# A prompt attention turn over two query heads of both key-value heads instead of four of one

## The chip, the cores and the metric

The kernel runs on one core of one Trainium2 chip. The metric is device time in microseconds (us) for one execution; the time before is the median of three runs. All data are 32-bit floats.

## The reference, cut to what matters

One inference step of a hybrid decoder layer for a prompt of 512 tokens and 8 samples of 8 tokens: one projection, a sliding-window attention group and an RWKV-7 group on its columns, an output projection, and a routed mixture of experts. The change touches the prompt's attention alone: 8 query heads in 2 groups (one per key-value head), head size 64, in banded blocks of 128 positions with a learned sink logit per query head.

```python
def window_attention_banded(q, k, v, sinks):          # H = 2 key-value heads, G = 4 query heads each
    ...
    kw = jnp.concatenate([jnp.concatenate([pad, kb[:, :-1]], 1), kb], axis=2)   # block before and own block
    vw = jnp.concatenate([jnp.concatenate([pad, vb[:, :-1]], 1), vb], axis=2)
    s = jnp.einsum("bnqhgd,bnkhd->bnhgqk", qb, kw).astype(F32) * ATT_SCALE
    ...
    p = sink_softmax(s, mask[None, :, None, None], sinks[:, :, None, None])
    o = jnp.einsum("bnhgqk,bnkhd->bnqhgd", p.astype(v.dtype), vw)
```

## The kernel before

The five engines run programs written out by hand, with a semaphore for each hand-over. The input projection goes through 20 column tiles of 128 columns (`project`, L754: eight products of 128x128 by 256 or 328 tokens for each half of the tokens). Tiles 0 to 7 are the small low-rank inputs, the queries, keys and values; tiles 8 to 19 belong to the RWKV group. While these last twelve tiles are projected, the attention runs beside them, one turn after another. A 32-bit product shows as two instructions on TensorE, so counts in the trace are twice those in the code.

The queries lie in `qT[128, 4, 512]`: partitions 0 to 63 hold the heads of key-value head 0, partitions 64 to 127 those of key-value head 1, and the middle index is the query head in its group. Keys (`kT`) are split over the partitions in the same way, and values (`Vt`) over the columns. There are nine turns n: n = 0 to 7 for the prompt (block n // 2, key-value head n % 2, its four query heads) and n = 8 for all samples. With k = ct - 8, the loop body for column tile ct issues on each engine:

- TensorE (L865 to L880): `project(ct)`; `pv(k-3)`, the value products (L836, L837); `scores(k)`, the score products (L801; L812 and L813 for the samples); `p_turn(k-2)`, eight transposes of the probabilities (L827); and in four of six bodies `head_sum` (L859, L861), column sums for the RWKV group.
- VectorE (L1819 to L1840): `mix(ct)` (L1707 to L1715), then `normalise(k-1)` (L1761 to L1763), `pt_copy(k-2)` (L1770, the second half of the transposed probabilities), `row_max(k)` (L1741 to L1754, mask, maximum, sink), and a part of the RWKV preparation: `prep_a` (L1781 to L1789) when k % 3 is 2, `prep_b` with a reciprocal of 576 elements (L1797) when k % 3 is 0, the rest of `prep_b` and `prep_c` when k % 3 is 1.
- ScalarE (L1469 to L1494): `scale_mix(ct)` (L1388, L1390), `pv_copy(k-3)` (L1441, from bank 5 to `mixA`), `pt_copy(k-2)` (L1432, the first half), `exps(k)` (L1425), and parts of the preparation (L1452 to L1467, the square roots L1456 and L1457).

Waits that matter here: `scores(n)` waits until `row_max(n-1)` has read banks 3 and 4. `p_turn(n)` waits for `normalise(n)` and for `pv_copy(n-1)`, since it writes bank 5. `pv(n)` waits for both copies of turn n. `head_sum(n)` waits for `mix` of its own column tile. `mix` waits for `scale_mix`, and each projected half waits until the third part before it has been read out of its bank. Banks 0 to 2 go round among projected halves and head sums, 3 and 4 hold scores, 5 and 6 the transposed probabilities, 5 also the value products, 7 the head sums.

Two other places use parts of the array: `lora` (L773) makes, in pairs, products over partitions 0 to 63 and 64 to 127 into different banks (its last four over all 128 partitions), and `out_proj` for the last token tile (L1165) alternates between two halves of the output columns, with 64 stationary columns each.

Of the kernel before, what the change touches and what calls it, by code (L numbers as in the profile page):

```python
# [9 lines left out]
ACT = mybir.ActivationFunctionType  # L10
# [5 lines left out]
P = 128  # L16
# [49 lines left out]
def load_count(nm, x):  # L66
# [13 lines left out]
MU, OMU, W0, A0, KK_, KA, RK, GNG, GNB, SINK, SINKD, RB, NPV = (  # L80
    0, 14, 28, 32, 36, 40, 44, 48, 52, 56, 64, 66, 82)
# [78 lines left out]
def hymba_step(nc, i_, o_):  # L160

    with ExitStack() as ctx:
# [35 lines left out]
        consts, par = v2(o_const, NCONST), v2(o_par, NPV)  # L198
        xT = v3(o_xt, KT, 584)
        mixA = v3(o_mixa, 4, NT)  # L200
# [6 lines left out]
        qT = v3(u, 4, NP_); u += 4 * NP_  # L207
        qTs = v4(u, NB, 4, TS); u += 4 * NS
        kT = v2(u, P + NP_); u += P + NP_
        kTs = v2(u, NS); u += NS  # L210
        vT = v2(u, NT); u += NT
        Vt = v3(u, 5, P); u += 5 * P
# [7 lines left out]
        PT = v3(u, 2, 512); u += 1024  # L220
# [108 lines left out]
        ps = ctx.enter_context(nc.psum_tensor("ps", [P, 8, 512], F32))  # L329
# [72 lines left out]
        def par_rows(p):  # L402
            return slice(64 * p, 64 * p + 64)
# [324 lines left out]
        def _(pe):  # L728
            mm = pe.matmul
# [64 lines left out]
            def scores(n):  # L794
                if n >= 1:
                    pe.wait_ge(sem("s_read"), n)
                if n < 8:
                    nb, kv = n // 2, n % 2
                    r = slice(kv * 64, kv * 64 + 64)
                    for g in range(4):  # L800
                        ins = mm(ps[:, 3 + g // 2, (g % 2) * 256:(g % 2) * 256 + 256],  # L801
                                 qT[r, g, nb * P:(nb + 1) * P], kT[r, nb * P:(nb + 2) * P], start=True, stop=True)
                else:
                    pe.wait_ge(sem("kv_tok"), 4)
                    for kv in range(2):
                        r = slice(kv * 64, kv * 64 + 64)
                        for b in range(NB):
                            q = qTs[r, b].rearrange("p g t -> p (g t)")
                            o = slice(32 * (b % 4), 32 * (b % 4) + 32)
                            c = (b // 4) * 192  # L810
                            tp = (kv * 64, 32 * (b % 4))
                            mm(ps[o, 3 + kv, c:c + P], q, kcT[r, b, :], start=True, stop=True)  # L812
                            ins = mm(ps[o, 3 + kv, c + P:c + 192], q, kTs[r, :], start=True, stop=True)  # L813
                ins.then_inc(sem("s_ps"), 1)
# [15 lines left out]
            def pv(n):  # L830
                pe.wait_ge(sem("pt_act"), n + 1)
                pe.wait_ge(sem("pt_dve"), n + 1)
                if n < 8:
                    nb, kv = n // 2, n % 2
                    r = slice(kv * 64, kv * 64 + 64)
                    mm(ps[r, 5, :], Vt[:, nb, r], PT[:, 0, :], start=True, stop=False)  # L836
                    ins = mm(ps[r, 5, :], Vt[:, nb + 1, r], PT[:, 1, :], start=False, stop=True)  # L837
                else:
                    for kv in range(2):
                        r = slice(kv * 64, kv * 64 + 64)  # L840
                        for b in range(NB):
                            c = (kv * 2 + b // 4) * P + 32 * (b % 4)
                            mm(ps[r, 5, b * 32:b * 32 + 32], vc[:, b, r], PT[:, 0, c:c + 32], start=True, stop=False)
                            ins = mm(ps[r, 5, b * 32:b * 32 + 32], Vs[0:NS, r], PT[0:NS, 1, c:c + 32],
                                     start=False, stop=True)
                ins.then_inc(sem("pv_ps"), 1)
# [18 lines left out]
            for ct in range(COLT):  # L865
# [5 lines left out]
                if ct >= RW0:  # L871
                    k = ct - RW0
# [369 lines left out]
            for k in range(5):  # L1242
                ins = mm(ps[:, RANKB, (k + 1) * E:6 * E].rearrange("p (i e) -> p i e", e=E), ONE,
                         CH[:, k:k + 1, :].to_broadcast([P, 5 - k, E]), start=False, stop=k == 4)
# [4 lines left out]
            for n in range(20):  # L1249
                k, i, h = n // 10, n // 2 % 5, n % 2  # L1250
                ins = mm(ps[0:CAP, 2, 0:NBLK], OH[:, 5 * k + i, 0:CAP], TI[:, 5 * k + i, h, :], start=n == 0, stop=n == 19)
# [112 lines left out]
        def _(act):  # L1364
# [69 lines left out]
            def pv_copy(n):  # L1434
                act.wait_ge(sem("pv_ps"), n + 1)
                if n == 0:
                    act.wait_ge(sem("rows_zero"), 16 * (BLOCKS - LATE + 2))
                if n < 8:
                    nb, kv = n // 2, n % 2
                    r = slice(kv * 64, kv * 64 + 64)  # L1440
                    ins = A(mixA[r, :, nb * P:(nb + 1) * P], ps[r, 5, :].rearrange("p (g t) -> p g t", g=4), ACT.Copy)  # L1441
                else:
                    src = ps[:, 5, 0:256].rearrange("p (b g t) -> p g b t", g=4, t=TS)
                    for g in range(4):
                        ins = A(mixA[:, g, NP_:NT].rearrange("p (b t) -> p b t", t=TS), src[:, g], ACT.Copy)
                T.up(ins, "pv_evac")
# [241 lines left out]
        def _(dve):  # L1688
# [40 lines left out]
            def row_max(n):  # L1729
                dve.wait_ge(sem("s_ps"), n + 1)  # L1730
                if n == 0:
                    dve.wait_ge(sem("ld_const"), 16)
                if n >= 2:
                    dve.wait_ge(sem("pt_ps"), 2 * (n - 1))
                w = 256 if n < 8 else 192
                Sn = Sb[:, n % 2, 0:4 * w].rearrange("p (g w) -> p g w", g=4)
                st = att_st[:, n % 2]
                if n < 8:
                    nb, kv = n // 2, n % 2
                    m = C("band")[:, 256 * (nb > 0):256 * (nb > 0) + 256].unsqueeze(1).to_broadcast([P, 4, 256])  # L1740
                    T.link(TT(Sn, ps[:, 3:5, :].rearrange("p a (g w) -> p (a g) w", g=2), m, ALU.add), "s_read")  # L1741
                    sink = par[:, SINK + 4 * kv:SINK + 4 * kv + 4]
                else:
                    dm = C("bandd").rearrange("p (b w) -> p b w", w=192)
                    for kv in range(2):
                        ins = TT(Sn[:, 2 * kv:2 * kv + 2, :],
                                 ps[:, 3 + kv, 0:384].rearrange("p (b w) -> p b w", w=192), dm, ALU.add)
                    T.link(ins, "s_read")
                    sink = par[:, SINKD:SINKD + 2].unsqueeze(2).to_broadcast([P, 2, 2])
                T.link(dve.tensor_reduce(st[:, 0, :], Sn, AX, ALU.max), "dve_step")  # L1750
                f = (lambda a: a) if n < 8 else (lambda a: a.rearrange("p (k b) -> p k b", k=2))
                T.link(TT(f(st[:, 0, :]), f(st[:, 0, :]), sink, ALU.max), "dve_step")
                T.link(TSc(st[:, 1, :], st[:, 0, :], -1.0, None, ALU.mult), "dve_step")
                T.up(TT(f(st[:, 2, :]), sink, f(st[:, 1, :]), ALU.add), "s_max")  # L1754
# [550 lines left out]
```

## Time and profile before

| what | us |
|---|---|
| median of three runs (879.76 to 886.33) | 879.77 |
| span of the profiled execution | 880.0 |
| TensorE busy | 774.0 |
| VectorE busy | 365.5 |
| ScalarE busy | 181.5 |

The span runs from the first to the last instruction of one execution. PE is TensorE's products, PEld its weight loads, DVE is VectorE, ACT ScalarE, POOL GpSimd, SP SyncE. In rows of the timeline, `ps` is the accumulator memory and `arena` the one large tensor in which nearly everything lies; the text in brackets is the idle time of the engine before the row and what ended it.

### The profile page before, as it was taken

What the parts mean: (1) busy time and instruction counts of PE and PEld (TensorE: products, weight loads), DVE (VectorE), ACT (ScalarE), POOL (GpSimd) and SP (SyncE); (2) the same over time, 40 slices, a digit from 0 to 9 for tenths busy, and PEclk for the clock granted to TensorE, in tenths of its full rate; (3) what the DMA queues carried; (4) which work ended last, traced back from release to release, by engine and by line L of the source; (5) the groups of instructions that cost most, each with busy time, mean ns of one, the idle gap of its engine ahead of it and who ended that gap; (6) DMA issues with size and microseconds to landing.
All of it is one profiled execution on the core that took longest, in us unless ns stands there. A gap on an engine that the chain in (4) does not pass through costs nothing.

```text
span 880.0 us, 15637 instructions
## 1 busy us (share of the span) xinstructions
PE 774.0 (88%) x6843; PEld 474.5 (54%) x6843; DVE 365.5 (42%) x684; ACT 181.5 (21%) x396; POOL 69.9 (8%) x84
## 2 busy tenths in 40 slices
PE   4999999999999789987899971999999999999830
PEld 3767776657689679974644541444334433443210
DVE  1100257878644765635774458300000000000976
ACT  1222135354232222241310010111111111111200
POOL 0040000000000000004150001000000000103230
PEclk8999999999979999999999975999999999999975
DMA  9484111000070000000049711799889999999872
GB/s 310 142 306 171 58 49 48 25 1 1 1 230 4 2 16 4 4 3 1 1 147 411 294 36 48 265 430 363 330 339 425 426 418 340 424 404 389 339 244 120
DMA packets 36314, 166.52 MB, mean 189 GB/s; under 512 B 13572, under 2 KB 16132, under 8 KB 29844
## 3 DMA queue, kind: packets, MB, share of 16 engines
q1 hardware_dynamic: 26432, 130.33, 38.7%
q0 software_dynamic: 7280, 25.96, 8.1%
q10 hardware_dynamic: 2532, 9.21, 2.6%
q8 instruction: 55, 0.90, 0.4%
q14 instruction: 15, 0.12, 0.1%
HBM read 143.65 MB, written 21.87 MB: 188 GB/s over the span
## 4 chain that ended last, share of the span: by engine, by line
PE 75%; DVE 11%; DMA 6%; ACT 3%; issue 3%; POOL 1%; POOLq 0%; ACTq 0%; SPq 0%; DVEq 0%
PE ps L1285 18%; PE ps L754 16%; PE ps L1308 9%; PE ps L1165 7%; PE ps L963 2%; PE ps L947 2%; DMA arena<-expert_rows,smalli 2%; PE ps L981 2%; PE ps L935 1%; PE ps L1271 1%; PE ps L801 1%; DVE arena L1797 1%; DMA expert_rows<-arena 1%; PE ps L910 1%; PE ps L773 1%
## 5 line engine op out<-in xcount | busy, mean ns | idle before, releaser
L1285 PE MATMUL ps<-arena 128*32 128x512 f32 (+2 forms) x800 | 183.1, 595 | 1.9 <-issue 1.0
L754 PE MATMUL ps<-arena 128*128 128x256 f32 (+1 forms) x640 | 163.8, 414 | 0.6 <-ACT arena L1377 0.6
L754 PEld LDWEIGHTS ps<-arena 128*128 128x128 f32 x640 | 120.9, 191 | 35.6 <-ACT arena L1377 0.8
L1285 PEld LDWEIGHTS ps<-arena 128*32 128x32 f32 (+2 forms) x800 | 67.8, 139 | 108.2 <-issue 106.9
L1308 PE MATMUL ps<-arena 128*32 128x512 f32 (+2 forms) x400 | 93.3, 602 | 6.2 <-ACT arena L1627 6.2
L2188 DVE TENSOR_TENSOR arena<-arena,ps 128x512 f32<-128x512 f32 x13 | 8.9, 687 | 159.4 <-PE ps L1285 159.4
L1308 PEld LDWEIGHTS ps<-arena 128*32 128x32 f32 (+2 forms) x400 | 33.5, 140 | 57.3 <-issue 50.9
L1165 PE MATMUL ps<-arena 128*128 128x512 f32 (+1 forms) x160 | 62.9, 594 | 0.0
L1165 PEld LDWEIGHTS ps<-arena 128*128 128x128 f32 (+1 forms) x160 | 26.0, 178 | 33.0 <-issue 32.4
L2194 DVE COPY arena<-ps 128x512 f32<-128x512 f32 x13 | 9.0, 690 | 64.0 <-PE ps L1308 64.0
L632 POOL DMA_INDIRECT arena<-x_rows,smalli x13 | 12.3, 948 | 289.7 <-PE ps L1271 206.5
L963 PE MATMUL ps<-arena 64*64 64x64 f32 x672 | 28.7, 220 | 4.7 <-DVE arena L1887 4.5
L615 POOL TENSOR_TENSOR arena<-arena 128x512 f32<-128x512 f32 x4 | 4.5, 1126 | 354.3 <-ACT arena L1552 354.3
L1614 ACT ACTIVATE arena<-ps 128x512 f32<-128x512 f32 x13 | 7.8, 597 | 107.7 <-PE ps L1271 107.7
L947 PE MATMUL ps<-arena 64*64 64x64 f32 x672 | 28.2, 219 | 0.0
L1522 ACT ACTIVATE arena<-ps 128x256 f32<-128x256 f32 (+1 forms) x44 | 16.5, 375 | 56.3 <-PE ps L947 56.3
L963 PEld LDWEIGHTS ps<-arena 64*64 64x64 f32 x672 | 24.7, 134 | 5.8 <-DVE arena L1887 5.7
L1425 ACT ACTIVATE arena<-arena,att_st 128x256 f32<-128x256 f32 (+1 forms) x36 | 17.6, 492 | 35.3 <-DVE att_st L1754 35.3
L947 PEld LDWEIGHTS ps<-arena 64*64 64x64 f32 x672 | 24.6, 135 | 0.1
L1719 DVE COPY arena<-ps 128x512 f32<-128x512 f32 x1 | 0.7, 693 | 57.3 <-PE ps L782 57.3
L1627 ACT ACTIVATE arena<-ps 128x512 f32<-128x512 f32 x13 | 7.8, 597 | 78.2 <-PE ps L1294 75.0
L1621 ACT ACTIVATE arena<-ps 128x512 f32<-128x512 f32 x13 | 7.8, 597 | 74.0 <-PE ps L1285 74.0
(350 smaller groups left out, 1030.0 us busy)
## 6 DMA issues: line engine op xcount, KB each, us to landing
arena<-in_w_gate SPq DMA_DIRECT2D x16, 2048.0 KB, 10.6
arena<-in_w_up SPq DMA_DIRECT2D x16, 2048.0 KB, 13.5
arena<-in_w_down SPq DMA_DIRECT2D x16, 2048.0 KB, 17.4
arena<-in_win SPq DMA_DIRECT2D x20, 512.0 KB, 3.6
expert_rows<-arena POOLq DMA_DIRECT2D x15, 512.0 KB, 11.9
expert_rows<-arena ACTq DMA_DIRECT2D x10, 512.0 KB, 10.0
arena<-in_wo SPq DMA_DIRECT2D x1, 4096.0 KB, 12.6
arena<-in_x_prompt ACTq DMA_DIRECT2D x4, 512.0 KB, 7.4
```

What stands on the lines that cost most here:

```text
L632: pool.indirect_dma_start(out=xg[0:CAP, e % 2, :], out_offset=None, in_=x1d[:, :], in_offset=bass.IndirectOffsetOnAxis(ap=idx_i[0:CAP, e:e ...
L754: ins = mm(ps[:, bank_of[part, ct], 0:n], ring[:, ct % RING, k, :], xT[:, k, lo:lo + n], start=k == 0, stop=k == KT - 1)
L947: ins = mm(ps[r, bank, c], X[g][r, c], ident[r, r], start=True, stop=True)
L963: ins = mm(ps[r, 4 + g, c], BG[g][r, s * P + 64:(s + 1) * P], X[g][r, c], start=True, stop=True)
L981: ins = mm(ps[r, 6 + g, c], XT[g][r, c], W1[g][r, c], start=True, stop=True)
L1165: ins = mm(half, m, wo[:, k, h * 512:(h + 1) * 512], start=k == 0, stop=k == KT - 1)
L1285: ins = mm(ps[lo:hi, bank, :], xgT[b % 2][:, k, lo:hi], W[place(nm, x)][:, k, :], start=k == 0, stop=k == KT - 1)
L1308: ins = mm(ps[lo:hi, 5 + h, :], hT[b % 2][:, k, lo:hi], WD[x % 3][:, k, h * 512:(h + 1) * 512], start=k == 0, stop=k == FT - 1)
L1425: A(Sn[:, g, :], Sn[:, g, :], ACT.Exp, bias=st[:, 1, g:g + 1], accum_out=st[:, 3, g:g + 1])
L1522: T.up(A(XT[g][:, 0:W], ps[:, bank, 0:W], ACT.Copy), "xt2_ev")
L2188: T.up(TT(hh[0:R_, b % 2, :], sg[0:R_, b % 2, :], ps[0:R_, 3, :], ALU.mult), "h_ready")
L2194: T.up(dve.tensor_copy(yst[0:R_, b % 2, 512:D], ps[0:R_, 6, :]), "y_dve")
```

## The change

A prompt turn n still belongs to block n // 2, but takes two query heads (2 * (n % 2) and the next) of both key-value heads. The score products of the two key-value heads alternate between partitions 0 to 63 and 64 to 127 and write banks 3 and 4; before, all four of a turn used the same partitions. The value products are four of 128x64 by 128x256, alternating between the two halves of the output partitions of bank 5; before, there were two of 128x64 by 128x512 into one half. The copy out of bank 5 has 128 partitions by 256 elements instead of 64 by 512. The sinks of the four heads are picked with a stride. Turn 8 (the samples) and everything else is as before.

```diff
--- before.py
+++ after.py
@@ -795,11 +795,12 @@
                 if n >= 1:
                     pe.wait_ge(sem("s_read"), n)
                 if n < 8:
-                    nb, kv = n // 2, n % 2
-                    r = slice(kv * 64, kv * 64 + 64)
-                    for g in range(4):
-                        ins = mm(ps[:, 3 + g // 2, (g % 2) * 256:(g % 2) * 256 + 256],
-                                 qT[r, g, nb * P:(nb + 1) * P], kT[r, nb * P:(nb + 2) * P], start=True, stop=True)
+                    nb, pair = n // 2, n % 2
+                    for g in range(2):
+                        for kv in range(2):
+                            r = par_rows(kv)
+                            ins = mm(ps[:, 3 + kv, g * 256:g * 256 + 256], qT[r, 2 * pair + g, nb * P:(nb + 1) * P],
+                                     kT[r, nb * P:(nb + 2) * P], start=True, stop=True)
                 else:
                     pe.wait_ge(sem("kv_tok"), 4)
                     for kv in range(2):
@@ -831,10 +832,10 @@
                 pe.wait_ge(sem("pt_act"), n + 1)
                 pe.wait_ge(sem("pt_dve"), n + 1)
                 if n < 8:
-                    nb, kv = n // 2, n % 2
-                    r = slice(kv * 64, kv * 64 + 64)
-                    mm(ps[r, 5, :], Vt[:, nb, r], PT[:, 0, :], start=True, stop=False)
-                    ins = mm(ps[r, 5, :], Vt[:, nb + 1, r], PT[:, 1, :], start=False, stop=True)
+                    for kb in range(2):
+                        for kv in range(2):
+                            ins = mm(ps[par_rows(kv), 5, 0:256], Vt[:, n // 2 + kb, par_rows(kv)],
+                                     PT[:, kb, kv * 256:kv * 256 + 256], start=kb == 0, stop=kb == 1)
                 else:
                     for kv in range(2):
                         r = slice(kv * 64, kv * 64 + 64)
@@ -1436,9 +1437,9 @@
                 if n == 0:
                     act.wait_ge(sem("rows_zero"), 16 * (BLOCKS - LATE + 2))
                 if n < 8:
-                    nb, kv = n // 2, n % 2
-                    r = slice(kv * 64, kv * 64 + 64)
-                    ins = A(mixA[r, :, nb * P:(nb + 1) * P], ps[r, 5, :].rearrange("p (g t) -> p g t", g=4), ACT.Copy)
+                    nb, pair = n // 2, n % 2
+                    ins = A(mixA[:, 2 * pair:2 * pair + 2, nb * P:(nb + 1) * P],
+                            ps[:, 5, 0:256].rearrange("p (g t) -> p g t", g=2), ACT.Copy)
                 else:
                     src = ps[:, 5, 0:256].rearrange("p (b g t) -> p g b t", g=4, t=TS)
                     for g in range(4):
@@ -1736,10 +1737,10 @@
                 Sn = Sb[:, n % 2, 0:4 * w].rearrange("p (g w) -> p g w", g=4)
                 st = att_st[:, n % 2]
                 if n < 8:
-                    nb, kv = n // 2, n % 2
+                    nb, pair = n // 2, n % 2
                     m = C("band")[:, 256 * (nb > 0):256 * (nb > 0) + 256].unsqueeze(1).to_broadcast([P, 4, 256])
                     T.link(TT(Sn, ps[:, 3:5, :].rearrange("p a (g w) -> p (a g) w", g=2), m, ALU.add), "s_read")
-                    sink = par[:, SINK + 4 * kv:SINK + 4 * kv + 4]
+                    sink = par[:, SINK:SINK + 8].rearrange("p (k g) -> p k g", k=2)[:, :, 2 * pair:2 * pair + 2]
                 else:
                     dm = C("bandd").rearrange("p (b w) -> p b w", w=192)
                     for kv in range(2):
@@ -1748,7 +1749,7 @@
                     T.link(ins, "s_read")
                     sink = par[:, SINKD:SINKD + 2].unsqueeze(2).to_broadcast([P, 2, 2])
                 T.link(dve.tensor_reduce(st[:, 0, :], Sn, AX, ALU.max), "dve_step")
-                f = (lambda a: a) if n < 8 else (lambda a: a.rearrange("p (k b) -> p k b", k=2))
+                f = lambda a: a.rearrange("p (k b) -> p k b", k=2)
                 T.link(TT(f(st[:, 0, :]), f(st[:, 0, :]), sink, ALU.max), "dve_step")
                 T.link(TSc(st[:, 1, :], st[:, 0, :], -1.0, None, ALU.mult), "dve_step")
                 T.up(TT(f(st[:, 2, :]), sink, f(st[:, 1, :]), ALU.add), "s_max")
```

## Rows read from the trace of the kernel before

**Rows 1.** The page, part 1: busy time, share, instructions.

```profile
PE 774.0 (88%) x6843; PEld 474.5 (54%) x6843; DVE 365.5 (42%) x684; ACT 181.5 (21%) x396; POOL 69.9 (8%) x84
```

**Rows 2.** Windows, two stretches: length, busy time of each engine, TensorE's clock, DMA.

```profile
core 0: us, PE busy (x) PEld busy (x) DVE busy (x) ACT busy (x) POOL busy (x), PEclk, DMA share, GB/s
154.00:168.00 14.00, 12.71 (x52) 8.46 (x52) 12.87 (x28) 5.48 (x14) 0.00 (x0) 1.00 0.10 32
168.00:184.00 16.00, 16.00 (x72) 11.05 (x71) 11.87 (x21) 7.21 (x19) 0.00 (x0) 1.00 0.02 7
```

**Rows 3.** Chain of waits, 90 to 270 us: shares by line; start, length, piece.

```profile
by line: PE ps L754 42.3%; PE ps L801 6.4%; DVE arena L1797 4.2%; PE ps L827 4.1%; issue 3.1%; PE ps L836 2.8%; ACT arena L1425 2.8%; PE ps L843 2.5%; PE ps L844 2.5%; PE ps L837 2.4%; PE ps L859 2.2%; PE ps L910 2.0%; DVE att_st L1750 1.9%
...
149.78 3.77 DVE arena L1797
```

**Rows 4.** Timeline, TensorE, one step: start, length, line, names, shapes, count.

```profile
136.44 1.07 PE L836 MATMUL ps<-arena 128*64 128x512 f32 x2
...
138.30 1.99 PE L801 MATMUL ps<-arena 64*128 64x256 f32 x8
140.22 1.09 PE L827 MATMUL ps<-arena 128*128 128x128 f32 x8
```

**Rows 5.** Timeline, TensorE: L773 with 64 and with 128 rows.

```profile
37.24 1.30 PE L773 MATMUL ps<-arena 64*128 64x512 f32 x8
38.47 8.14 PE L754 MATMUL ps<-arena 128*128 128x256 f32 x32
...
74.33 2.27 PE L773 MATMUL ps<-arena 128*128 128x512 f32 x8
76.44 8.09 PE L754 MATMUL ps<-arena 128*128 128x256 f32 x32
```

**Rows 6.** Timeline, TensorE: L1165 with 64 stationary columns, and what follows.

```profile
505.46 7.09 PE L1165 MATMUL ps<-arena 128*64 128x512 f32 x32
512.48 0.77 PE L1210 MATMUL ps<-arena 128*128 128x128 f32 x5
```

**Rows 7.** Timeline, VectorE: L1770 of steps 2, 3, 4 (with L1763), 5, 6, 8.

```profile
128.67 0.69 DVE L1770 COPY arena<-ps 128x512 f32<-128x512 f32 x1 [0.16 <-PE ps L827]
...
141.35 0.69 DVE L1770 COPY arena<-ps 128x512 f32<-128x512 f32 x1 [1.33 <-PE ps L827]
...
156.54 1.23 DVE L1763 TENSOR_TENSOR arena<-arena,att_st 128x1024 f32<-128x1024 f32 x1
...
157.68 0.69 DVE L1770 COPY arena<-ps 128x512 f32<-128x512 f32 x1
...
170.41 0.69 DVE L1770 COPY arena<-ps 128x512 f32<-128x512 f32 x1 [2.02 <-PE ps L827]
...
183.09 0.69 DVE L1770 COPY arena<-ps 128x512 f32<-128x512 f32 x1 [1.33 <-PE ps L827]
...
211.62 0.69 DVE L1770 COPY arena<-ps 128x512 f32<-128x512 f32 x1 [1.50 <-PE ps L827]
```

**Rows 8.** Timeline, TensorE: the head sum of step 4.

```profile
156.37 1.10 PE L859 MATMUL ps<-arena 128*128 128x512 f32 x2 [1.29 <-DVE arena L1712]
```

**Rows 9.** Timeline, step 10: ScalarE's copy, transposes; then durations (min/median/max ns) of L1405.

```profile
234.02 0.59 ACT L1441 ACTIVATE arena<-ps 64x512 f32<-64x512 f32 x1 [1.33 <-PE ps L837]
234.76 1.06 PE L827 MATMUL ps<-arena 128*128 128x128 f32 x8 [0.77 <-ACT arena L1441]
...
L1405 ACT ACTIVATE arena<-ps x6: 385/385/386, 42.2 to 90.2; 128x256 f32<-128x256 f32 x6
```

**Rows 10.** Timeline, TensorE: two idle times; windows with the clock (columns of rows 2).

```profile
301.83 0.38 PE L963 MATMUL ps<-arena 64*64 64x64 f32 x5 [3.19 <-DVE arena L1887]
...
519.29 1.01 PE L1220 MATMUL ps<-wr,arena 128*128 128x16 f32 x4 [4.02 <-DVE rt L2003]
...
298.00:302.00 4.00, 0.81 (x27) 0.67 (x25) 3.97 (x3) 0.14 (x1) 0.00 (x0) 1.00 0.00 0
...
518.60:520.00 1.40, 0.71 (x4) 0.74 (x4) 0.54 (x2) 0.00 (x0) 0.00 (x0) 0.50 0.40 91
...
402.50:405.80 3.30, 3.30 (x20) 2.10 (x19) 1.54 (x3) 0.00 (x0) 0.84 (x3) 0.50 0.00 0
249.00:259.00 10.00, 9.14 (x62) 7.87 (x66) 2.90 (x5) 5.08 (x11) 0.00 (x0) 0.50 1.05 353
```

## The prediction

> **What bounds the kernel now.** The change touches the stage in which the input projection and the attention are interleaved, from about 105 to 245 us. I read four views. The page gives TensorE 88% of the span over the whole kernel [rows 1], which is a mean over stages, so I looked at the stage itself. The windows show it is not uniform: from 168 to 184 us TensorE is busy all 16 us, but from 154 to 168 us it has 12.71 of 14 while VectorE has 12.87 [rows 2]. The chain of waits over 90 to 270 us says the same: 42% of it is the projection (L754), but single VectorE pieces lie on it, above all the reciprocal of L1797 with 3.77 us [rows 3]. So TensorE time taken out is worth its full length in some steps of the loop and nothing in others. The timeline gives the pieces.
>
> Step k is the loop body for column tile 8+k: project, value products of turn k-3, scores of turn k, transposes of turn k-2, head sums.
>
> **The change part by part.** *Score products.* Before, four products of 64x128 by 64x256 use one row half; each is two instructions, eight in all. From the start of L801 to the next line: 140.22 - 138.30 = 1.92 us [rows 4], that is eight times 0.215 plus 0.19 for filling and draining. After, neighbours use different row halves and different banks. The trace has this shape: L773 with 64 rows alternates the two row halves in two banks and takes 38.47 - 37.24 = 1.23 us for four long and four short instructions, and with 128 rows the same columns take 76.44 - 74.33 = 2.11 us [rows 5]. The row halves run at the same time. So 4 x 0.215 + 0.19 = 1.06 us: 0.86 saved per turn.
>
> *Value products.* Before, two products of 128x64 by 128x512: 138.30 - 136.44 = 1.86 us [rows 4], four instructions of 0.43 and 0.15 around them. After, eight instructions of 256 columns, neighbours in different column halves. The nearest rows are L1165 with 64 columns, where two column halves alternate: 32 instructions of 512 in 512.48 - 505.46 = 7.02 us [rows 6], 0.22 each, against 0.43 alone; they pair. There the halves write two banks, here both write bank 5, in different partitions. Bounds: paired, 4 x 0.215 + 0.15 = 1.01 us; not paired, 8 x 0.215 + 0.15 = 1.87. I take paired, since nothing else differs from the near row: 0.85 saved per turn. The extra weight loads lie beside the products, as in those 32.
>
> *The copy out of bank 5* (L1441) goes from 64x512 (0.59) to 128x256; an ACT copy of that shape takes 0.385 (L1405) [rows 9]: 0.20 less, of use only where TensorE waits for it. The sinks on VectorE stay four values per partition, costed at nothing; if that is wrong it is some hundredths on eight turns. No DMA or queue order changes.
>
> Gross on TensorE: 8 x (0.86 + 0.85) = 13.7 us.
>
> **What of this reaches the end.** The copy of the second transposed half on VectorE (L1770) shows the slack, because VectorE's order is fixed: mix, normalise, L1770, scores' row maximum. Where it waits for nothing, it starts 157.68 - 156.54 = 1.14 us after L1763 starts, 0.09 before that one (1.23) ends; so its slack is its idle time plus 0.09 [rows 7].
>
> 1. Steps 0 to 4. Scores 0 and 1 are alone on TensorE: step 2 comes 1.72 earlier. From there VectorE is the limit, with only its two waits to give: 0.16 + 0.09 in step 2 and 1.33 + 0.09 in step 3. TensorE is ready: 1.72 plus 3 x 0.86 by its transposes of step 3, less some 0.4 in which they wait for the copy of L1441. So 1.72 + 0.25 + 1.42 = 3.4 us. Then the row maximum, the exponentials, the square root and the reciprocal of L1797 follow one another, and the head sum of step 4 waits for the mix behind them. Before it waited 1.29 us [rows 8], once here and once in step 7; now it waits about 3.6. Whatever step 4 saves on TensorE is lost.
> 2. Step 5: TensorE sets the pace, 1.72 more; L1770 has 2.02 + 0.09 to give [rows 7]. Total 5.1.
> 3. Step 6: TensorE saves 1.72, L1770 has 1.33 + 0.09 to give [rows 7], so 1.42. Total 6.5. Step 7 is like step 4: nothing, and a wait of about 3.3 us.
> 4. Step 8: only value products change (scores there are the samples'): 0.86; L1770 has 1.50 + 0.09 [rows 7]. Total 7.4.
> 5. Steps 9 and 10 have no score products; the transposes wait for L1441 (0.77 idle in step 10 [rows 9], as long in step 9), so each gets 0.86 + 0.20 = 1.06. Total 9.5.
>
> From step 11 on all is as before and moves as a whole: what follows waits on the projection's end, the states or the norms.
>
> A page speaks against counting TensorE's time alone. The Trainium skill, "TensorEngine Tiling (Array Packing)", PSUM Bottleneck, says that tiling speeds the array but not the evacuation, which may become the bound. By the array alone the sum would be 13.7; by that rule it is less, as the waits above have it.
>
> The profiled execution's span is 880.0 us, the median 879.77, so the sum stands against either: 879.8 - 9.5 = **870.3 us**, ratio 0.989.
>
> **Rivals.** (A) *The clock falls in the new waits.* TensorE idles about 3.6 us in step 4 and 3.3 in step 7. Before, an idle of 3.19 us went by at full clock (window 298 to 302 us), one of 4.02 us ended at half; a stretch of 402.5 to 405.8 us ran at 0.50 [rows 10]. Mine lie between. A fall costs half of such a stretch, 1.7 us, as the projection behind it sets the pace: 872.0 with one, 873.7 with two. Against it: the 10 us at 0.50 from 249 to 259 us [rows 10], where small sample products run, may also begin later or end earlier when they move, worth up to about 2 us the other way. The Trainium skill, "TensorE: Matmul & The Clock Gate", What's actually happening, says that the gate is set by how busy TensorE has recently been; the rows just named agree.
>
> (B) *The change doesn't do what it says in one part.* If column halves that share a bank do not pair, the gain shrinks to scores, less in step 3: about 3.0 + 0.86 + 0.86 + 0.4 from the copy: 874.7. If only the value products pair: 0.86 in steps 3, 5, 6 and 8, and 2 x 1.06, 5.6: 874.2. For it: no row has column halves of 128 rows alternating in one bank. Against: rows 5 and 6 show each kind of pairing [rows 5, 6].
>
> (C) *Given back later.* A later stage might be set by something that does not move with the projection: 879.8. Against it: each queue there waits on semaphores of the work before.
>
> (D) *Slower.* The lower clock persists. To eat 9.5 us it must cover 19 us of work that TensorE sets, and 37 us to be 1% slower. It decides when the two new idles keep the clock at 0.50 through two whole steps. Before, dense projection never ran so; price at 37 us: 888.8.
>
> **How the numbers follow.** The forecast, 868.5 to 871.7, holds with 0.62, A with 0.17, B with 0.10, C with 0.06, D with 0.05. What a measurement tells from no change is about 1%, and that edge, 871.0, cuts through the forecast: of its 0.62 I put two thirds, 0.41, past it, and 0.05 from A (a fall here, a gain at the samples): 0.46 faster. D gives 0.05 slower; the rest, 0.49, is within 1%. The range reaches down by the 2 us at the samples and a little of rounding, up over B: 868 to 875.5.
>
> **What would show it.** Right: L801 eight instructions in about 1.06 us; value products eight in 1.01; L1441's line near 0.39; TensorE idle 3 to 4 us ahead of the head sum in steps 4 and 7, released by the mix; the end of the projection near 235 us. Wrong: value products at 1.87 (B), a granted clock of 0.5 near 153 or 191 us (A), a projection that ends 9 us earlier with the same end of the kernel (C).

## The result and the profile after

The changed kernel takes 877.42 us (median of 19 runs, 875.29 to 883.59). The kernel before, run beside it on the same chip, takes 881.17 us (19 runs, 879.08 to 888.75). The ratio is 0.9946, 95% interval 0.9931 to 0.9962: 3.75 us faster, where 9.5 were forecast (870.3 us). The gain is clear of the noise, but below the 1% that the prediction takes as the least that a measurement tells from no change. The time lies above the range of 868 to 875.5.

The profiled execution of the changed kernel has a span of 873.6 us and took 875.46; that of before has 880.0. Here is part 1 of the page after, to set beside [rows 1]:

```profile
PE 768.2 (88%) x6875; PEld 475.6 (54%) x6875; DVE 363.9 (42%) x684; ACT 179.6 (21%) x396; POOL 68.8 (8%) x84
```

The pieces that the change touches, in the timeline of the changed kernel (start, length, engine, line, names, shapes, count, idle time before and its releaser). A line that the prediction quotes has moved by one or by more: value products are L837 now, scores L802, transposes L828, the head sum L860, the copy on VectorE L1771, the reciprocal L1798.

```profile
143.96 1.09 PE L837 MATMUL ps<-arena 128*64 128x256 f32 x8
144.97 1.13 PE L802 MATMUL ps<-arena 64*128 64x256 f32 x8
146.04 1.09 PE L828 MATMUL ps<-arena 128*128 128x128 f32 x8
150.76 2.04 PE L860 MATMUL ps<-arena 128*128 128x512 f32 x2 [3.63 <-DVE arena L1713]
...
191.06 1.39 PE L860 MATMUL ps<-arena 128*128 128x512 f32 x2 [3.29 <-DVE arena L1713]
```

From the start of the value products to that of the scores it is 144.97 - 143.96 = 1.01 us, from there to the transposes 1.07: both kinds pair, as forecast (1.01 and 1.06; 1.86 and 1.92 before, [rows 4]). The idle times ahead of the head sums of steps 4 and 7 are 3.63 and 3.29 us, as forecast (3.6 and 3.3; 1.29 before, [rows 8]). The copy out of bank 5, in the view of line L1441 (durations minimum/median/maximum in ns, when, shape):

```profile
L1441 ACT ACTIVATE arena<-ps x8: 383/385/387, 133.5 to 225.9; 128x256 f32<-128x256 f32 x8
```

What was not forecast stands in the windows of the changed kernel (stretch, length, busy time with instructions of TensorE, weight load, VectorE, ScalarE and GpSimd, TensorE's granted clock, DMA share, GB/s):

```profile
148.00:150.70 2.70, 0.00 (x0) 0.00 (x0) 2.62 (x6) 0.63 (x1) 0.00 (x0) 1.00 0.00 0
150.80:154.10 3.30, 3.30 (x7) 2.09 (x8) 3.23 (x5) 0.00 (x0) 0.00 (x0) 0.50 0.00 0
154.30:161.00 6.70, 6.70 (x29) 5.13 (x28) 5.38 (x13) 2.53 (x10) 0.00 (x0) 1.00 0.00 0
...
191.80:195.10 3.30, 3.30 (x9) 2.40 (x8) 3.27 (x4) 0.00 (x0) 0.00 (x0) 0.50 0.00 0
```

In this execution the idle itself passes at full clock (2.4 GHz). The 3.3 us behind it, head sum and projection without a gap, run at half (1.2 GHz), and then the clock is back. Both new idles end so.

**Where the time went.** I cut each execution at two places, the first score product and the first value product of the samples. The stretch between the two is the stage that the prediction works out. First before; then the changed kernel, with the stretch of the samples' value products as a second row:

```profile
105.64:244.70 139.06, 134.94 (x609) 93.01 (x608) 97.97 (x169) 56.26 (x144) 0.00 (x0) 1.00 0.07 23
```

```profile
103.42:236.40 132.98, 124.70 (x642) 89.45 (x641) 97.63 (x169) 54.38 (x144) 0.00 (x0) 0.97 0.08 24
236.40:246.88 10.48, 9.62 (x66) 7.83 (x65) 5.14 (x9) 1.37 (x6) 0.00 (x0) 0.65 0.95 377
```

The stage is 6.1 us shorter. The start-up before it is 2.2 us shorter, which is chance (it ends between 103.4 and 106.3 us in the executions profiled here), and all behind the stage is 880.0 - 244.7 = 635.3 us before and 873.6 - 236.4 = 637.2 after, 1.9 longer. Sum: -2.2 - 6.1 + 1.9 = -6.4 us, the difference of the spans.

### The profile page after: what moved, and what is told of

Same layout as the page of the kernel before. It is cut to its first block, busy times and chain, and to the rows that moved or that the text cites. A ratio compares the mean times of both kernels' runs of the same rounds, so it can differ in the third digit from the quotient of the medians.

```text
span 873.6 us, 15701 instructions
## 1 busy us (share of the span) xinstructions
PE 768.2 (88%) x6875; PEld 475.6 (54%) x6875; DVE 363.9 (42%) x684; ACT 179.6 (21%) x396; POOL 68.8 (8%) x84
## 4 chain that ended last, share of the span: by engine, by line
PE 75%; DVE 10%; DMA 6%; ACT 4%; issue 3%; POOL 1%; ACTq 0%; POOLq 0%; DVEq 0%
PE ps L1286 18%; PE ps L754 16%; PE ps L1309 9%; PE ps L1166 7%; PE ps L964 2%; PE ps L948 2%; DMA arena<-expert_rows,smalli 2%; PE ps L982 2%; PE ps L936 2%; PE ps L1272 1%; DVE arena L1798 1%; PE ps L773 1%; PE ps L1221 1%; DMA expert_rows<-arena 1%; PE ps L991 1%
## 5 line engine op out<-in xcount | busy, mean ns | idle before, releaser
L754 PE MATMUL ps<-arena 128*128 128x256 f32 (+1 forms) x640 | 165.3, 417 | 0.6 <-ACT arena L1378 0.6
L754 PEld LDWEIGHTS ps<-arena 128*128 128x128 f32 x640 | 122.1, 193 | 35.9 <-ACT arena L1378 0.7
L964 PE MATMUL ps<-arena 64*64 64x64 f32 x672 | 29.6, 225 | 4.0 <-DVE arena L1888 3.8
L948 PE MATMUL ps<-arena 64*64 64x64 f32 x672 | 29.8, 226 | 0.0
L964 PEld LDWEIGHTS ps<-arena 64*64 64x64 f32 x672 | 25.6, 139 | 5.0 <-DVE arena L1888 4.8
L948 PEld LDWEIGHTS ps<-arena 64*64 64x64 f32 x672 | 26.0, 141 | 0.2
```

What stands on the lines that cost most here:

```text
L754: ins = mm(ps[:, bank_of[part, ct], 0:n], ring[:, ct % RING, k, :], xT[:, k, lo:lo + n], start=k == 0, stop=k == KT - 1)
L948: ins = mm(ps[r, bank, c], X[g][r, c], ident[r, r], start=True, stop=True)
L964: ins = mm(ps[r, 4 + g, c], BG[g][r, s * P + 64:(s + 1) * P], X[g][r, c], start=True, stop=True)
```

## The experiments

Theory (T): every term of the sum holds, and what is missing in the stage is the clock that falls in the two new idles (rival A of the prediction). Rivals: the pieces of the projection became longer for another reason, such as the packed products themselves; the gain is lost behind the stage; one of the two pairings gives nothing. All ratios are to the kernel before on the same chip, with 95% intervals.

**1. Work without use in the new idles** (e1_fill). Three extra products ahead of the wait for the mix, into bank 7, which the head sum overwrites:

```diff
                 pe.wait_ge(sem(("hsum_in_a", "hsum_in_b")[n % 2]), n // 2 + 1)
+                if n in (1, 3):
+                    for _ in range(3):
+                        mm(ps[:, 7, :], C("blk"), xT[:, 0, 0:NP_], start=True, stop=True)
                 if n < 6:
```

> The changed kernel, with three products of 128x128 by 128x512 put into the two new idle times of TensorE (ahead of the head sums of steps 4 and 7; they write bank 7, which the head sum overwrites). They take about 2.6 us of idles of 3.6 and 3.3 us and delay nothing. Theory 1 (the clock falls in the new idles and the projection behind runs at half): the granted clock stays at 1.00 there, steps 5 and 8 start 1.7 us earlier each, 3.4 us in all: ratio to the kernel before about 0.9907. Theory 2 (the shortfall lies behind the stage, in the recurrent group or later): no change, 0.9946.

Ratio 0.9899 (0.9872 to 0.9926), 874.27 against 883.21 us. From its timeline and its windows:

```profile
147.83 2.74 PE L859 MATMUL ps<-arena 128*128 128x512 f32 x6
...
151.53 1.13 PE L863 MATMUL ps<-arena 128*128 128x512 f32 x2 [0.97 <-DVE arena L1716]
```

```profile
104.28:233.78 129.50, 126.54 (x654) 89.42 (x653) 97.67 (x169) 54.34 (x144) 0.00 (x0) 1.00 0.08 25
```

The idles are down to 0.97 and 0.63 us, the clock stays at 1.00 throughout the stage, and the stage takes 129.50 us: 139.06 - 129.50 = 9.56 us saved, against the 9.5 of the sum. In the stage, work that computes nothing takes back what the falls cost: 132.98 - 129.50 = 3.48 us. By whole times the fill is just clear of the changed kernel's first ratio (0.9931 to 0.9962) but not of its second (e5, 0.9899 to 0.9951), so the reading rests on the stage and its clock.

The steps agree too. Counted from the first score product, the head sum of step 4 starts 50.73 us on before (156.37 [rows 8]) and 47.25 in e1, 3.48 earlier where the sum had 3.4. That of step 7, first before and then in e1:

```profile
198.11 1.10 PE L859 MATMUL ps<-arena 128*128 128x512 f32 x2 [1.29 <-DVE arena L1712]
190.10 1.13 PE L863 MATMUL ps<-arena 128*128 128x512 f32 x2 [0.63 <-DVE arena L1716]
```

It is 92.47 us on before and 85.82 in e1, 6.65 earlier, where the sum had 6.5. So the 9.5 is not an accident of errors that cancel.

**2. The same kernels again** (e5_changed_again, e9_before_again). Is the fall the rule or one execution's?

> The changed kernel once more, as the partner of the runs beside it on one chip, and to see whether the clock falls in steps 4 and 7 in another execution too. Theory 1 (the idles of 3.6 and 3.3 us bring the falls): at least one fall there again, ratio to the kernel before near 0.9946. Theory 0 (the falls in the first profile were chance): none, and then the ratio would have to come out nearer to 0.989.

> The kernel before once more, for a second profile. Theory 1: its idle of 1.3 us in steps 4 and 7 lets the clock stay at 1.00 there, as in the first profile. Theory 0 (the clock falls by chance, whatever the idle): a fall there in one of them is as likely as in the changed kernel.

e5: 0.9925 (0.9899 to 0.9951), 878.16 against 883.82 us. Its windows, the stage and the two falls:

```profile
104.42:239.89 135.47, 127.16 (x641) 91.09 (x641) 97.68 (x169) 54.57 (x144) 0.00 (x0) 0.95 0.08 24
...
151.30:158.00 6.70, 6.22 (x14) 4.41 (x15) 6.49 (x13) 1.22 (x5) 0.00 (x0) 0.50 0.00 0
192.30:199.00 6.70, 5.48 (x12) 3.85 (x13) 6.49 (x13) 0.47 (x2) 0.00 (x0) 0.50 0.00 0
```

At the same idles (3.64 and 3.30 us) the clock is at half for 6.7 us each time, twice as long as in the first execution, and falls before they end: the head sums start at 151.78 and 193.52 us, 0.5 and 1.2 us into the two stretches at half. The two falls cost the stage 135.47 - 129.50 = 5.97 us. Both idles stand unchanged in e3 (3.63 and 3.27 us) and e8 (3.64 and 3.29) below, and the clock is at half behind both there as well (151.9 to 155.2 and 192.9 to 196.2 us in e3, 153.9 to 157.2 and 194.9 to 198.2 in e8): eight such idles in four executions, eight falls. The kernel before, profiled again, has no fall in the stage (one run, 881.33 us, span 879.4):

```profile
105.18:244.26 139.08, 134.94 (x609) 93.02 (x608) 98.05 (x169) 56.26 (x144) 0.00 (x0) 1.00 0.07 23
```

It has one elsewhere, though, at the very wait that the prediction leaned on: the idle of 3.19 us ahead of L963, which passed at full clock in the first profile [rows 10], is 3.20 us long here, and a little over 1 us behind its end the clock goes to half.

```profile
301.50 0.68 PE L963 MATMUL ps<-arena 64*64 64x64 f32 x16 [3.20 <-DVE arena L1887]
...
302.70:306.00 3.30, 3.30 (x65) 3.23 (x63) 2.28 (x4) 0.77 (x2) 0.00 (x0) 0.50 0.03 5
```

**3. A shorter fill** (e6_fill_short: one extra product in place of three).

> As the fill of three products, but with one, 0.86 us. The idle left is about 2.7 us in step 4 and 2.4 us in step 7. Theory 1 with idle length as what counts: the nearest rows are idles of 2.1 us, at whose end the clock stayed up in the kernel before; so no fall, or one in some executions, ratio 0.990 to 0.992. If the falls stay as they were, 0.9946.

Ratio 0.9924 (0.9896 to 0.9953), stage 132.86 us. Idles of 2.69 and 2.33 us remain, and behind both the clock falls, where none or few falls were expected. So extra work ahead of the wait is not enough by itself; the 0.97 us that three products leave passed, the 2.33 us that one leaves did not.

```profile
152.36 1.97 PE L863 MATMUL ps<-arena 128*128 128x512 f32 x2 [2.69 <-DVE arena L1716]
...
152.60:155.90 3.30, 3.30 (x8) 1.99 (x8) 3.25 (x4) 0.00 (x0) 0.00 (x0) 0.50 0.00 0
193.50:196.80 3.30, 3.30 (x10) 2.62 (x9) 3.27 (x4) 0.00 (x0) 0.00 (x0) 0.50 0.00 0
```

**4. Without the wait for the mix** (e2_no_mix_wait). The head sum then waits for its own input alone, and the projection for the mix behind it:

```diff
-                if n < 6:
-                    pe.wait_ge(sem("mixed"), 2 * (6 + n // 2 * 3 + n % 2))
```

> The changed kernel without the head sums' wait for the mix of their own column tile (their operands and banks have waits of their own). The head sums of steps 4 and 7 come right behind the transposes, and the projection behind waits only until the first half of the mix has freed its bank, which is 0.8 us earlier. Theory 1: the idle shrinks from 3.6 to about 1.8 us, 1.8 us less per period of three steps (head sum of 1.1 moved into it, 0.8 of wait gone), and no fall of the clock there, 1.7 more: 2 x 3.5 = 7 us, ratio about 0.987. Theory 2: only the 3.6 us of the waits, 0.990, with the rest missing still.

Ratio 0.9888 (0.9857 to 0.992), 873.86 us.

```profile
152.59 2.80 PE L754 MATMUL ps<-arena 128*128 128x256 f32 x7 [2.03 <-DVE arena L1706]
...
191.23 1.10 PE L754 MATMUL ps<-arena 128*128 128x256 f32 x4 [1.68 <-DVE arena L1706]
...
153.20:156.50 3.30, 3.30 (x10) 2.60 (x9) 3.23 (x5) 0.00 (x0) 0.00 (x0) 0.50 0.00 0
```

The wait moves onto the projection and is 1.6 us shorter each time. The clock falls once, behind the idle of 2.03 us, and not behind the one of 1.68. The stage is 127.99 us with that one fall.

**5. Without the reciprocal** (e4_no_reciprocal). This kernel leaves out the normalisation of the keys, so that VectorE's chain ahead of the mix is short:

```diff
-                    T.link(dve.reciprocal(s, s), "dve_step")
+                    T.link(TSc(s, s, 0.0, 0.1, ALU.mult, ALU.add), "dve_step")
```

> The changed kernel with the reciprocal of 576 elements on VectorE (3.75 us, four times) replaced by an operation that writes a constant (about 0.5 us): the normalisation of the RWKV keys is left out. Theory 1 (steps 4 and 7 are set by VectorE's chain behind that reciprocal): the mix comes 3.2 us earlier in steps 4 and 7, TensorE's idle there shrinks to 0.1 to 0.4 us, no fall of the clock, so 2 x (3.2 + 1.7) = 9.8 us less: ratio about 0.984, some more from the fourth reciprocal later. Theory 3 (another wait holds the head sum): the idle stays over 2 us and the ratio above 0.990.

Ratio 0.9767 (0.9733 to 0.9802), 863.31 us.

```profile
149.02 1.10 PE L860 MATMUL ps<-arena 128*128 128x512 f32 x2 [0.35 <-DVE arena L1713]
```

```profile
104.96:228.00 123.04, 121.32 (x641) 87.37 (x640) 87.80 (x169) 54.34 (x144) 0.00 (x0) 1.00 0.09 26
```

The stage is 6.46 us shorter than in e1, with the clock full in both, and TensorE is busy 121.32 of 123.04 us. So what steps 4 and 7 give away lies behind VectorE's reciprocal and not in the evacuations of the packed products. The whole time fell by more than was expected (0.984), since the fourth reciprocal, behind the stage, is gone too: from the stage's end to the end it is 861.9 - 228.0 = 633.9 us, where the changed kernel has 637.2. The chain of waits of the changed kernel (start, length, piece) shows the place; its first row is ScalarE loading the table for the square root:

```profile
141.64 1.28 ACT L1457
144.18 3.76 DVE arena L1798
147.96 0.77 DVE arena L1800
148.75 0.77 DVE arena L1801
150.76 2.04 PE ps L860 x2
```

**6. Scores alone** (e7_scores_alone). The value products use the whole array (128x128 by 128x256, no column halves, half of each result unused), and each half is copied out by its own instruction; only the scores are packed.

```diff
-                    for kb in range(2):
-                        for kv in range(2):
-                            ins = mm(ps[par_rows(kv), 5, 0:256], Vt[:, n // 2 + kb, par_rows(kv)],
+                    for kv in range(2):
+                        for kb in range(2):
+                            ins = mm(ps[:, 5, kv * 256:kv * 256 + 256], Vt[:, n // 2 + kb, :],
...
```

> The changed kernel with the value products undone: four of 128x128 by 128x256, which fill the whole array and can't run side by side (the half of each result that isn't wanted is thrown away), and two copies of 64x256 behind them. Only the score products pair. The sum without the clock: VectorE's chain 3.0 us in steps 0 to 4, 0.86 in each of steps 5 and 6, nothing in steps 9 and 10 or some tenths lost there to the second copy: 4.5 us. TensorE's idle in steps 4 and 7 is then 2.0 to 2.5 us. Theory 1: no or few falls there, ratio about 0.995, as much as the whole change gives with its two falls. Theory 2 (the clock in these steps is of no account): about half of what the whole change gives, 0.997.

Ratio 0.9949 (0.9924 to 0.9973). The value products take 1.89 us:

```profile
145.84 1.89 PE L837 MATMUL ps<-arena 128*128 128x256 f32 x8
...
152.30 2.05 PE L860 MATMUL ps<-arena 128*128 128x512 f32 x2 [2.48 <-DVE arena L1714]
...
152.40:155.70 3.30, 3.30 (x7) 2.09 (x8) 3.23 (x5) 0.00 (x0) 0.00 (x0) 0.50 0.00 0
193.70:197.00 3.30, 3.26 (x14) 2.57 (x15) 3.23 (x5) 0.00 (x0) 0.00 (x0) 1.00 0.00 0
```

The stage is 135.33 us with one fall (3.4 us at half, 1.7 of cost), behind the idle of 2.48 us and not behind the second, of 2.29. Without it about 133.6: the scores give some 5.4 us and the value products the other 4.1. I had worked out 4.5 for the scores, 1 too few. By whole times this kernel and the changed one (0.9949 and 0.9925 in one session) can't be told apart: by these stages the value products' 4.1 us stand against falls that cost 3.48 or 5.97 us in the changed kernel and 1.7 here.

**7. The order of the products** (e3_other_order). The loops over the key-value heads go outside, so that neighbours in the program use the same half:

```diff
-                    for g in range(2):
-                        for kv in range(2):
+                    for kv in range(2):
+                        for g in range(2):
```

and the same for kb and kv in the value products.

> The changed kernel with the same products in another order: both score products of key-value head 0, then both of head 1, and the value products in the same way, so that neighbours in the program use the same half of the array. Theory P (only neighbours in the program pair): half of each group runs alone, scores about 1.5 us instead of 1.07 and value products about 1.5 instead of 1.02; TensorE loses 0.45 to 0.9 us in each of steps 2, 3, 5, 6, 8, 9 and 10, about 4 us: ratio near 0.999. Theory Q (the engine looks ahead over several products): the durations and the ratio stay, 0.9946.

Ratio 0.9934 (0.9909 to 0.9959).

```profile
132.68 1.09 PE L837 MATMUL ps<-arena 128*64 128x256 f32 x8
133.70 1.14 PE L802 MATMUL ps<-arena 64*128 64x256 f32 x8
...
146.01 1.14 PE L802 MATMUL ps<-arena 64*128 64x256 f32 x8
147.08 1.09 PE L828 MATMUL ps<-arena 128*128 128x128 f32 x8
```

The value products still take 133.70 - 132.68 = 1.02 us, and the scores 147.08 - 146.01 = 1.07 for eight instructions. The single records of the scores start in pairs 14 ns apart (the first at 133.699 and 133.713 us). They don't say which half a record belongs to; since four products in one half took 1.92 us [rows 4], I take the two of a pair to be in different halves, though another product stands between them in the program. Within these four products the order does not matter.

**8. The reciprocal moved** (e10_late_reciprocal). VectorE's reciprocal and the two products behind it are made one step later, where the rest of the preparation is, so that they stand behind the head sum's mix and not ahead of it (ScalarE's square root stays where it was):

```diff
-                    if k >= 3 and k % 3 == 0:
-                        prep_b(k // 3 - 1, range(2))
                     if k >= 4 and k % 3 == 1:
-                        prep_b(k // 3 - 1, range(2, 5))
+                        prep_b(k // 3 - 1)
```

> The changed kernel with VectorE's reciprocal and the two products behind it moved from the end of step 3 (6, 9) to step 4 (7, 10), behind the row maximum, so that the mix of step 4 does not stand behind it. Theory 1: the head sums of steps 4 and 7 come right behind the transposes, no idle of 3.6 us and no fall there; some of it comes back as a wait of the projection of step 6 for the bank that the bonus sums free, 1 to 2 us; 4 to 6 us less than the changed kernel: ratio 0.987 to 0.989. If VectorE's total is the limit (Theory 4), the wait moves to step 6 in full and the ratio stays near 0.993.

Ratio 0.987 (0.9832 to 0.9909), 871.42 against 882.27 us.

```profile
148.39 1.02 PE L860 MATMUL ps<-arena 128*128 128x512 f32 x2
...
161.97 3.26 PE L754 MATMUL ps<-arena 128*128 128x256 f32 x14 [1.36 <-DVE arena L1818]
...
211.43 1.06 PE L828 MATMUL ps<-arena 128*128 128x128 f32 x8 [2.00 <-ACT arena L1441]
```

```profile
104.83:232.99 128.16, 121.37 (x641) 87.37 (x640) 95.75 (x166) 54.22 (x144) 0.00 (x0) 1.00 0.08 25
```

The idle ahead of the head sum is gone and the clock stays full. VectorE's work is now late two steps on (1.36 us ahead of L754), and behind that idle the clock stays up, as it does behind one of 2.00 us later. The stage is 10.9 us shorter than before.

**9. The samples' value products in pairs** (e8_sample_pairs). Behind the stage stand small products that use the same column halves, but head after head; here the heads alternate:

```diff
-                    for kv in range(2):
-                        r = slice(kv * 64, kv * 64 + 64)
-                        for b in range(NB):
...
+                    for b in range(NB):
+                        for part in range(2):
+                            for kv in range(2):
+                                r = par_rows(kv)
...
```

> The changed kernel with the samples' value products (turn 8, ahead of the recurrent group, 9.1 us in the kernel before, the second half of it at half clock) in another order: for each sample the products of the two key-value heads stand side by side in the program, in the two column halves, instead of all of head 0 first. Theory R (neighbours in different column halves pair, as in the prompt's turns): 16 pairs of two instructions at about 0.23 us, 3.7 to 5 us in all, and less time at half clock: 4 to 5 us less than the changed kernel, ratio near 0.9895. Theory S (these products are short, and what they cost is the change between products over 128 and over 64 rows): less than 1 us, ratio near 0.994.

Ratio 0.9886 (0.9859 to 0.9912), 873.93 against 878.16 for the changed kernel in the same session.

```profile
238.96:243.76 4.80, 3.93 (x65) 3.21 (x65) 4.06 (x7) 1.36 (x6) 0.00 (x0) 0.88 0.89 314
```

4.80 us in place of 10.48, and most of it at full clock, where the changed kernel has it at half for much of that time. 5.7 us in the stretch became 4.2 in the medians. That the products pair shows at equal clock. The first two rows are the changed kernel before its clock falls, the last two e12 (below), which has the same pairs:

```profile
236.40 0.30 PE L844 MATMUL ps<-arena 128*64 128x32 f32 x2
236.63 0.30 PE L845 MATMUL ps<-arena 64*64 64x32 f32 x2
...
234.46 0.31 PE L847 MATMUL ps<-arena 128*64 128x32 f32 x4
234.70 0.30 PE L849 MATMUL ps<-arena 64*64 64x32 f32 x4
```

Two instructions took 0.23 us from start to start, four in two halves 0.24. My estimate from these rows: 32 x 0.23 = 7.4 us against 16 x 0.24 = 3.8, so about 3.6 of the 5.7 us are the pairing and some 2 the clock.

**10. Together** (e11_fill_and_samples: 1 and 9; e12_late_and_samples: 8 and 9).

> The fill of three products and the samples' pairs together, on the changed kernel. If the two gains are independent, they add: the fill gave 3.4 us by the sum, the samples' pairs 4 to 5: ratio 0.984 to 0.986.

> The moved reciprocal and the samples' pairs together, on the changed kernel: the version meant to beat both. If both hold, ratio 0.980 to 0.984; if the moved reciprocal gives nothing, 0.989 as the samples' pairs alone.

e11: 0.9867 (0.983 to 0.9904), 872.12 us. e12: 0.9856 (0.9813 to 0.9898), 869.74 against 882.27 us, with the clock full through the stage and the samples:

```profile
106.30:234.46 128.16, 121.37 (x641) 87.37 (x640) 95.74 (x166) 54.26 (x144) 0.00 (x0) 1.00 0.08 25
234.46:239.20 4.74, 3.87 (x66) 3.17 (x65) 4.67 (x9) 1.37 (x6) 0.00 (x0) 1.00 0.88 304
```

e12 beats both kernels: 12.5 us below the kernel before. Both came out above what was expected (0.984 to 0.986, and 0.980 to 0.984): the gains do not add up in full. Between e11 and e12, and between e12 and e10 alone (0.987), these runs don't decide.

## Why the prediction was right and wrong

**The costs of the parts held.** Scores 1.07 us (forecast 1.06), value products 1.01 (1.01), the copy 0.385 (0.385). That value products whose column halves share bank 5 would pair was the term with the widest bounds; e7, whose value products use the whole array, needs 1.89 us. Rival B is out. The Trainium skill, "TensorEngine Tiling (Array Packing)", Gotcha 1: PSUM Pressure, keeps different row tiles out of the same bank at the same time. The scores here write different banks and take 1.07 us; the column halves, of which that section does not speak, did share one. Row halves share a bank elsewhere in this kernel, in different partitions (L963, sixteen instructions of 64x64, from 301.83 to 302.34 us in the kernel before); their records start in pairs 6 to 7 ns apart, so nothing is seen there of that restriction.

**What reaches the end held too.** With the clock kept up, the stage gives 9.56 us (e1) where the step-by-step sum says 9.5, its two head sums come 3.48 and 6.65 us earlier (3.4 and 6.5 by the sum), and the changed kernel's idles ahead of them are within 0.03 us of the forecast. The gross 13.7 us of TensorE do not arrive because of VectorE's reciprocal in steps 4 and 7; e4 takes it away and gains 6.5 more. The split between the two halves of the change was less exact (5.4 for the scores, not 4.5).

**The step that failed is the choice between forecast and rival A.** The prediction put the idles between one of 3.19 us that passed at full clock and one of 4.02 that did not [rows 10], and gave 0.62 to the clock staying up. It fell at both, in all four executions profiled that have these idles (the changed kernel, e5, e3, e8), and in neither profile of the kernel before in this stage. The falls cost 3.48 us in the first and 5.97 in e5. That it is the idle, and not the packing, e1 shows: packing as in the changed kernel, idles of 0.97 and 0.63 us, no fall. The 3.19 us of [rows 10] were a poor row to lean on, a single execution's: in e9 the same wait, 3.20 us, was followed by a fall. Idles of 2.69, 2.48, 2.33 and 2.03 us ended in a fall in e6, e7 and e2, while 2.29 us in e7 and 2.00 in e10 (ahead of L828, at 211.43 us) did not: an idle's length alone does not settle it. The Trainium skill, "TensorE: Matmul & The Clock Gate", What's actually happening, has the gate set by how busy TensorE has been of late. The fill agrees in direction: more work ahead of the wait, less idle, no fall. But the prediction's "the rows just named agree" went too far, since from 249 to 259 us the clock is at half while TensorE shows 9.14 of 10 us busy [rows 10].

**Rival A's own price was too small.** 1.7 us for a fall holds for the first execution (3.48 for two); in e5 each lasted 6.7 us and the two cost 5.97. So A reaches from 3.5 to 6.0 us for two falls, where the prediction had 3.4. The trace of before held a row for the longer fall, and it also goes against rival D's "Before, dense projection never ran so". Behind an idle of 4.67 us TensorE starts at 17.34 us, and the projection's first products, from 19.16 us, run at half; the whole stretch from 16.8 to 23.5 us has a clock of 0.50:

```profile
17.34 1.22 PE L743 MATMUL ps<-arena 72*128 72x72 f32 x8 [4.67 <-DMA arena<-in_xs]
...
19.20:23.50 4.30, 4.30 (x10) 3.46 (x11) 0.00 (x0) 0.00 (x0) 0.00 (x0) 0.50 1.05 432
```

**The basis was off.** "The sum stands against either" was wrong: a span is shorter than its run's time by 1.9 us (873.6 and 875.46, 879.4 and 881.33), so the span of 880.0 belongs to a run of about 881.9. The median of 19 runs is 881.17, 1.4 above the 879.77 of the three. With the right basis and rival A the sum is 881.2 - 9.5 + 3.5 to 6.0 = 875.2 to 877.7 us; measured were 877.42. That this reaches the measured time is in part luck, since it leaves out what happens behind the stage.

**A second step failed: "From step 11 on all is as before and moves as a whole".** Behind the stage the changed kernel is 1.9 us longer than before in its first profile and 3.2 in e5 (878.4 - 239.9 = 638.5 us against 635.3). By stages the first profile comes to 9.56 - 3.48 - 1.9 = 4.1 us saved; e5, one of the slower runs (880.35 us), to 0.4. So the shortfall is the falls in the stage and, in smaller part, time given back behind it.

**What stays open** is the cause of that second part. Of the 1.9 us, 0.5 lie in the samples' products, which run at half clock for longer, and 0.9 in the recurrent stage: from the end of the samples' products to the first product of the output projection it is 185.8 and 184.2 us in the two profiles of before, 186.7 in the changed kernel, 188.4 in e5 and 187.5 in e3. From the end of the samples' products to the end it is 625.3 and 625.0 us in the two profiles of before and 626.8 in the changed kernel, but also 626.8 in e1, 626.6 in e8, 628.3 in e5 and 634.5 in e11. Stretches at half clock between 278 and 307 us come and go among them (none in before, one in e9, two in e1, e5 and the changed kernel, none in e8), but do not settle it: e12 has none there and a recurrent stage of 189.0 us. No run isolates them. Nor is it settled why a fall lasts 3.4 us in one execution and 6.7 in another.

## What to carry to other kernels

Time taken off TensorE ahead of a wait that another engine ends comes back as idle, and the dense work behind that idle may run at half clock; price the fall (1.7 to 3 us each here) as part of the change wherever an idle grows as these did, from 1.29 to 3.6 us. The cure is to give TensorE something to do (e1, which kept 9.56 us of the stage) or to move the late engine's work (e10, which made it 10.9). Where a kernel has small products for two halves of the array, let the halves alternate everywhere: in the samples' products, which the change left alone, it gained 4.2 us, about as much as the whole change (e8), some of it through the clock.

## What the runs showed of the hardware

- Half-array products run side by side even when those of different halves are not neighbours in the program: the scores of e3 start in pairs 14 ns apart and take 1.07 us, as in the alternating order (1.92 in one half).
- In the samples' value products and the transposes behind them, in the changed kernel, the clock is at half for the whole stretch while TensorE shows 9.24 of 10.10 us busy (windows):

```profile
239.60:249.70 10.10, 9.24 (x52) 8.00 (x51) 2.65 (x5) 3.62 (x8) 0.00 (x0) 0.50 0.98 365
```

  The same products in pairs (e12) had full clock for their whole 4.74 us, with TensorE busy 3.87 us of it.
- The same idle in the same place had a fall of 3.4 us in one execution and of 6.7 in another (the changed kernel and e5), and another wait had no fall in one execution and one in the next (before and e9, 3.19 and 3.20 us).
